# Low weight parts kept in the raw weights' own memory, seven prepared units, wider groups at a stage border and split modulation sums, in a two-block transformer kernel

### Which function is being tuned?

```python
def first_block(x, ...):
    u = rms_norm(x, attn_norm_g)
    h = x + hybrid_mixer(u, ...)       # differential attention, NSA attention, gates, w_out
    u = rms_norm(h, ffn_norm_g)
    h = h + (silu(u @ w_gate) * (u @ w_up)) @ w_down
    return rms_norm(h, final_norm_g)

def second_block(x, c, ...):
    mod = silu(c) @ w_ada + b_ada      # one row of 6 * 1024: the modulation
    sh1, sc1, gt1, sh2, sc2, gt2 = split(mod, 6)
    h = rms_norm(x, g_mix) * (1 + sc1) + sh1
    x = x + gt1 * mixer(h, ...)        # mLSTM in two directions, multiscale pooling
    h = rms_norm(x, g_ffn) * (1 + sc2) + sh2
    x = x + gt2 * (square(relu(h @ w_ff1)) @ w_ff2)
    return rms_norm(x, g_final)
```

### Which lines change?

The weights' low parts are written over the raw weights they come from, so their own buffer goes; the memory makes 7 slabs instead of 5 and 7 prepared units instead of 4, and a slab comes free when TensorE has used its last unit. The first two projections of the second mixer (`q2`, `gu0`) are one sequence of units whose first group has six units, as has the last group of `down1`. NSA items of the attention are opened two at a time. The modulation sum takes two single-pass matmuls, on a high and a low part made by ScalarE and VectorE, instead of a float32 one (all but the first). A small activation stands at the start of ScalarE's program, and at the end the gain is multiplied in before the norm's factor is known, with ScalarE scaling one half of the row and VectorE the other. Several `advance` counts move other work between units accordingly. The core of the diff (ScalarE's program has the counterparts of the moved steps):

```diff
-RAW_SLABS = 5
+RAW_SLABS = 7
 UNIT = 1024
 HID_OFFSET = 152
-SPLIT_UNITS = 4
+SPLIT_UNITS = 7
+TURN_UNITS = 4
+BORDER_UNITS = 6
...
+    def low(self, u):
+
+        a = u["at"] * u["n"]
+        return self.low_parts[:, self.slabs[u["slab"]]["slot"], a:a + u["kn"] * u["n"]]
+
     def groups(self, name):
 
         units, by = self.chunks[name], self.by[name]
-        rest = len(units) % by
-        return ([units[:rest]] if rest else []) + [units[i:i + by] for i in range(rest, len(units), by)]
+        if isinstance(by, int):
+            rest = len(units) % by
+            by = ([rest] if rest else []) + [by] * (len(units) // by)
+        ends = list(itertools.accumulate(by))
+        return [units[end - n:end] for n, end in zip(by, ends)]
...
-        raw = sb("raw_weights", [P, RAW_SLABS, SLAB])
+
+        with ExitStack() as place:
+            raw = sb("raw_weights", [P, RAW_SLABS, SLAB], stack=place)
+        low_parts = sb("weights_low", [P, RAW_SLABS, SLAB], F32R)
         high = sb("weights_high", [P, SPLIT_UNITS, UNIT], F32R)
-        low = sb("weights_low", [P, SPLIT_UNITS, UNIT], F32R)
...
-        ones = sb("ones", [P, P])
+        ones_r = sb("ones", [P, P], F32R)
+        ones = ones_r[:, :].bitcast(F32)
...
+        W.join("q2 gu0", ("q2", "gu0"), (BORDER_UNITS, 2 * TURN_UNITS - BORDER_UNITS))
...
+        def opened_at(n):
+
+            if n < FIRST_NSA:
+                return [n]
+            return [n, n + 1] if n < N_ITEMS and (n - FIRST_NSA) % G == 0 else []
...
             def ada_sum(i):
                 key = ("ada", i)
                 bank = fill_next(key, "aux")
-                pe.wait_ge(ada_rows, KD * (i + 1))
                 pe.wait_ge(ones_set, 1)
-                filled(key, te.matmul(bank.ap[:, :], ones[:, :], ada_acc[:, i % 2, :], start=True, stop=True))
+                if i == 0:
+                    pe.wait_ge(ada_rows, KD)
+                    filled(key, te.matmul(bank.ap[:, :], ones, ada_acc[:, 0, :], start=True, stop=True))
+                    return
+                pe.wait_ge(ada_low_done, i)
+                te.matmul(bank.ap[:, :], ones_r[:, :], ada_hl[:, 0, :], start=True, stop=False)
+                filled(key, te.matmul(bank.ap[:, :], ones_r[:, :], ada_hl[:, 1, :], start=False, stop=True))
 
             def turn_ffn(t, h):
...
-            chunk = products("q2", uT_h, uT_l, mix2_inputs, pairs[0])
+            finish(chunk)
+
+            chunk = products("q2 gu0", uT_h, uT_l, mix2_inputs, {"q2": pairs[0], "gu0": pairs[1]})
+            advance(chunk, 5)
+            turn_mix2(1, 0)
+            advance(chunk, 1)
+            turn_mix2(1, 1)
             advance(chunk, 3)
-            turn_mix2(1, 0)
-            advance(chunk, 1)
-            turn_mix2(1, 1)
-            advance(chunk, 2)
             turn_qk("q2", 0)
-            finish(chunk)
-
-            chunk = products("gu0", uT_h, uT_l, mix2_inputs, pairs[1])
-            advance(chunk, 2)
+            advance(chunk, 3)
             turn_qk("q2", 1)
             finish(chunk)
 
@@ -935,8 +967,6 @@
             filled("gate_rows", last)
             advance(chunk, 2)
             turn_qk("k2", 0)
-            advance(chunk, 1)
-            ada_sum(8)
             finish(chunk)
 
...
+            act.wait_ge(ones_set, 1)
+            sc.activation(PT[:, 2, 0:1], ones[:, 0:1], ACT.Copy)
...
+            highs(SPLIT_UNITS - TURN_UNITS)
...
-                if n < N_ITEMS:
-                    item_exp(n)
+                for m in opened_at(n):
+                    item_exp(m)
...
+            def ada_high(i):
+                act.wait_ge(ada_rows, KD * (i + 1))
+                full(("ada", i - 1))
+                sc.activation(ada_hl[:, 0, :], ada_acc[:, i % 2, :], ACT.Copy).then_inc(ada_high_done, 1)
...
+            def first_half(t):
+                act.wait_ge(x_weighted, t + 1)
+                act.wait_ge(inverse_rms, 5 * NT + t + 1)
+                y = xn[:, t, half(0)]
+                sc.activation(y, y, ACT.Copy, scale=rms_end[t]).then_inc(first_halves, 1)
...
-                    h, l = (part[:, at, 0:size].rearrange("p (k n) -> p k n", k=u["kn"]) for part in (high, low))
                     dve.wait_ge(unit_high, i + 1)
+                    h, l = (a.rearrange("p (k n) -> p k n", k=u["kn"]) for a in (high[:, at, 0:size], W.low(u)))
                     v.tensor_tensor(l, W.view(u["slab"])[:, u["at"]:u["at"] + u["kn"], :], h.bitcast(F32),
                                     ALU.subtract).then_inc(unit_low, 1)
                     n_lows[0] = i + 1
                     if u["ends_slab"]:
-                        W.slabs[u["slab"]]["freed"] = (unit_low, i + 1)
+                        W.slabs[u["slab"]]["freed"] = (steps, u["used"])
...
+            def ada_low(i):
+                dve.wait_ge(ada_high_done, i)
+                v.tensor_tensor(ada_hl[:, 1, :], ada_acc[:, i % 2, :], ada_hl[:, 0, :].bitcast(F32),
+                                ALU.subtract).then_inc(ada_low_done, 1)
...
-            chunk = walk_to_boundary("down1")
+            chunk = walk("down1", lows)
             four_rows(chunk, 7, 0)
             for t in range(NT):
                 both_gained(t, 0)
-            advance(chunk, 4)
+            advance(chunk, 5)
             for k in range(4, 8):
                 advance(chunk, 1)
                 ada_row(7, k)
-            advance(chunk, 7)
+            advance(chunk, 2)
+            ada_low(7)
+            advance(chunk, 2)
             down_added(1, 0)
             two_norms(0)
-            finish(chunk)
+            advance(chunk, 1)
+            split_u(("mix2", 0, 0), 0, 0)
+            split_u(("mix2", 0, 1), 0, 4)
+            advance(chunk, 1)
             down_added(1, 1)
-            split_u(("mix2", 0, 0), 0, 0)
-            lows()
-            split_u(("mix2", 0, 1), 0, 4)
-            lows(2)
-
-
-            chunk = walk("q2", lows)
-            advance(chunk, 1)
+            advance(chunk, 2)
             two_norms(1)
             advance(chunk, 1)
+            for k in range(2):
+                split_u(("mix2", 1, k), 1, 4 * k)
+            finish(chunk)
+
+
+            chunk = walk("q2 gu0", lows)
+            advance(chunk, 7)
             ada_row(8, 0)
             ada_row(8, 1)
-            for k in range(2):
-                advance(chunk, 1)
-                split_u(("mix2", 1, k), 1, 4 * k)
-                if k == 0:
-                    ada_row(8, 2)
-            advance(chunk, 1)
-            ada_row(8, 3)
-            finish(chunk)
+            for k in (2, 3):
+                advance(chunk, 2)
+                ada_row(8, k)
 
             def gates_of_mixer2(t):
                 dve.wait_ge(gate_bias_landed, 32)
@@ -2329,8 +2395,7 @@
                                                   ALU.mult, ALU.mult)
...
             split_u(("ffn2", 0, 0), 0, 0)
-            lows()
             split_u(("ffn2", 0, 1), 0, 4)
-            lows(2)
...
             split_u(("ffn2", 1, 1), 1, 4)
+            lows(2)
             relu_squared(0)
+            lows()
...
             def ff2_added(h, t):
+
                 gated_added("ff2_", h, t, 10, 6 * NT + NT * h + t + 1)
+                dve.wait_ge(final2_gain_landed, 16)
+                v.tensor_tensor(xn[:, t, half(h)], x[:, t, half(h)], row_a[:, half(h)], ALU.mult).then_inc(x_weighted, 1)
 
             def final_norm(t):
                 taken(("ff2_1", t))
                 variance(end_sums[t], rms_end[t])
                 dve.wait_ge(inverse_rms, n_variances[0])
-                dve.wait_ge(final2_gain_landed, 16)
-                for h in range(2):
-                    v.scalar_tensor_tensor(xn[:, t, half(h)], x[:, t, half(h)], rms_end[t], row_a[:, half(h)], ALU.mult,
-                                           ALU.mult).then_inc(result_done, 1)
+                dve.wait_ge(x_weighted, NT + t + 1)
+                y = xn[:, t, half(1)]
+                v.tensor_scalar(y, y, rms_end[t], None, ALU.mult).then_inc(second_halves, 1)
...
-                    sp.wait_ge(result_done, n_stored)
+                    sp.wait_ge((first_halves, second_halves)[h], t + 1)
...
-    nc = _bacc.Bacc("TRN2", target_bir_lowering=False, num_devices=1)
+    nc = _bacc.Bacc("TRN2", target_bir_lowering=False, num_devices=1, dynamic_dma_scratch_size=4096)
```

More of the change, by code:

```diff
@@ L1 @@
+import itertools
 from contextlib import ExitStack
@@ L56, with __init__ @@
 class WeightPlan:
-    def __init__(self, raw):
-        self.raw = raw
+    def __init__(self, raw, low_parts):
+        self.raw, self.low_parts = raw, low_parts
         self.slabs, self.units, self.chunks, self.by = [], [], {}, {}
@@ L67, in slab, with split @@
         return i
-    def split(self, name, w, c0, n, starts=None, before=None, by=SPLIT_UNITS):
+    def split(self, name, w, c0, n, starts=None, before=None, by=TURN_UNITS):
         rows = w.shape[0] // P
@@ L77, in split @@
             for k in range(0, kn, 2):
```

(101 more changed lines are left out.)

38 lines of the change are left out of this document (20 added, 18 removed).

### What does the profiler show before the change?

How to read it: one execution, slowest core, us unless ns; L and a number is a source line. 1 busy time by engine, 2 the same in 40 slices (tenths; PEclk the granted TensorE clock), 3 DMA queues, 4 the chain that set the end, 5 groups by cost and what they waited for, 6 DMA issues and landing times.

```text
span 730.1 us, 9291 instructions
## 1 busy us (share of the span) xinstructions
PE 699.6 (96%) x3572; PEld 575.4 (79%) x3572; DVE 521.8 (71%) x800; ACT 364.6 (50%) x604; POOL 58.3 (8%) x96
## 2 busy tenths in 40 slices
PE   8999999898999999999999979999989999999996
PEld 7877877666777888888988868898768888887885
DVE  5856665756787788787676686776987777774844
ACT  6554555456345545344545346553544655542541
POOL 2261100300001100000000030000110000000000
PEclk9999999999999999999999999999999999999999
DMA  8869723233347687694767868653545555548441
GB/s 304 302 209 322 262 81 109 66 116 115 118 181 271 241 304 287 228 329 154 276 211 259 293 166 287 196 197 150 181 151 181 187 174 175 172 172 316 149 169 58
DMA packets 78828, 148.20 MB, mean 203 GB/s; under 512 B 3516, under 2 KB 14064, under 8 KB 78656
## 3 DMA queue, kind: packets, MB, share of 16 engines
q1 hardware_dynamic: 76480, 142.85, 56.5%
q0 software_dynamic: 1744, 4.58, 2.2%
q10 hardware_dynamic: 560, 0.18, 0.1%
HBM read 146.55 MB, written 1.05 MB: 202 GB/s over the span
## 4 chain that ended last, share of the span: by engine, by line
PE 77%; DVE 12%; ACT 6%; issue 3%; DMA 1%; POOL 1%; ACTq 0%; SPq 0%; DVEq 0%
PE bank L484 19%; PE bank L486 19%; PE bank L485 19%; PE bank L512 7%; DVE weights_low L1796 6%; PE bank L514 4%; ACT weights_high L1161 3%; PE bank L536 2%; PE bank L841 1%; ACT rows_c_d L1376 1%; DVE ada_acc L2119 1%; DVE uT L1817 1%; DVE score_negmax L2018 1%; PE bank L982 1%; PE bank L962 1%
## 5 line engine op out<-in xcount | busy, mean ns | idle before, releaser
L1796 DVE TENSOR_TENSOR weights_low<-raw_weights,weights_high 128x1024 fp32r<-128x1024 f32 (+4 forms) x222 | 258.9, 1182 | 133.6 <-ACT weights_high L1161 131.7
L1161 ACT ACTIVATE weights_high<-raw_weights 128x1024 fp32r<-128x1024 f32 (+4 forms) x222 | 224.3, 1021 | 166.1 <-PE bank L486 122.3
L484 PE MATMUL bank<-weights_high,uT 128*128 128x512 f32 (+4 forms) x560 | 222.8, 398 | 11.1 <-DVE uT L1817 8.3
L486 PE MATMUL bank<-weights_low,uT 128*128 128x512 f32 (+4 forms) x560 | 211.9, 378 | 0.0
L485 PE MATMUL bank<-weights_high,uT 128*128 128x512 f32 (+4 forms) x560 | 211.5, 378 | 0.0
L484 PEld LDWEIGHTS bank<-weights_high,uT 128*128 128x128 f32 x560 | 106.5, 190 | 35.3 <-issue 15.1
L486 PEld LDWEIGHTS bank<-weights_low,uT 128*128 128x128 f32 x560 | 106.2, 190 | 19.6
L485 PEld LDWEIGHTS bank<-weights_high,uT 128*128 128x128 f32 x560 | 106.7, 190 | 17.4 <-issue 1.7
L484 PE MATMUL bank<-weights_high,hidden_high 128*128 128x512 f32 x216 | 85.9, 398 | 0.4 <-DVE weights_low L1796 0.4
L486 PE MATMUL bank<-weights_low,hidden_high 128*128 128x512 f32 x216 | 84.2, 390 | 0.0
L485 PE MATMUL bank<-weights_high,hidden_low 128*128 128x512 f32 x216 | 84.1, 389 | 0.0
(11 more groups left out here) (271 smaller groups left out, 621.2 us busy)
## 6 DMA issues: line engine op xcount, KB each, us to landing
raw_weights<-in_w_ff SPq DMA_DIRECT2D x32, 1024.0 KB, 5.2
raw_weights<-in_w_in SPq DMA_DIRECT2D x24, 1024.0 KB, 6.1
raw_weights<-in_w_ada SPq DMA_DIRECT2D x24, 1024.0 KB, 7.4
raw_weights<-in_w_gate SPq DMA_DIRECT2D x10, 1024.0 KB, 5.8
raw_weights<-in_w_up SPq DMA_DIRECT2D x10, 1024.0 KB, 5.4
raw_weights<-in_w_down SPq DMA_DIRECT2D x10, 1024.0 KB, 5.4
raw_weights<-in_w_out SPq DMA_DIRECT2D x8, 1024.0 KB, 5.1
raw_weights<-in_w_in SPq DMA_DIRECT2D x4, 528.0 KB, 6.5
```

Of the source, the lines that this page charges most:

```text
L484: te.matmul(dst, xh, wh, start=u["opens"] and j == 0, stop=False)
L486: last = te.matmul(dst, xh, wl, start=False, stop=u["closes"] and j == u["kn"] - 1)
L1161: sc.activation(high[:, at, 0:u["kn"] * u["n"]].rearrange("p (k n) -> p k n", k=u["kn"]), W.view(u["slab"])[:, u["at"]:u["at"] + u["kn"], ...
L1796: v.tensor_tensor(l, W.view(u["slab"])[:, u["at"]:u["at"] + u["kn"], :], h.bitcast(F32), ALU.subtract).then_inc(unit_low, 1)
```

### How long did it take before?

| | before |
|---|---|
| median of 3 runs, us | 730.92 (730.39 to 731.43) |
| the profiled execution, us | 731.45 |
| its span, us | 730.1 |
| TensorE busy (matmul), us | 699.6 (96%) |
| VectorE busy, us | 521.8 (71%) |
| ScalarE busy, us | 364.6 (50%) |
| HBM read, MB | 146.55 |
| mean granted clock of TensorE | 0.991 |

### What was predicted before the run?

TensorE, busy 96% of the span, sets the end. Savings of 4.0 + 2.5 + 1.5 + 4.5 + 0.8 + 0.7 = 14.0 us, less 3.0, give 11.0 net: 730.9 to 720.0 us, between 715.5 and 725.0.

### What happened to the run time?

The edit cost 5.2% of the run time.

The changed kernel takes 769.59 us (766.14 to 771.37, 6 runs), against 730.77 us of the kernel before in the same runs: a ratio of 1.0524, 95% interval 1.0494 to 1.0555. The forecast was 720.0 us.

A forecast was written before the change was run, and what follows sets the result against it.

The forecast's parts named there:

- The step that failed: Late stage borders: seven prepared units let VectorE defer its weight parts there; no size of its own.
- all new waits: In-order queues: shifted work opens some new waits and part of a removed gap returns; 3.0 us taken off.
- strongest way to slower: Modulation-row stretches: slabs free on TensorE's use load too late, taking back 14 us, giving 733 us; slower had chance 0.04.
- Sums: Modulation sums: two single-pass matmuls take 0.42 us where one sum took 0.86; eleven save 4.8 us, counted as 4.5.
- Exponentials in pairs: Attention items: opening NSA items in pairs and the deeper lead return 1.5 us of 4.5 us waited for exponentials.
- Start: Kernel start: the table load of 1.28 us leaves the chain, saving 0.8 us.
- End: Kernel end: two scalings in series become two on two engines, gain multiplied under the squares, saving 0.7 us.
- Borders: Stage borders: 4.0 us back at the second mixer, slow clock included, and 2.5 us ahead of the two feed-forward stages.

### Why was the prediction wrong?

**The main cause.** The kernel got 38.8 us slower because its weights were requested too shortly before their preparation was wanted. With six prepared units in place of seven, and the same order of work, the time is 731.2 us against 770.9 us. The weights part of the change alone (low parts over the raw weights, slabs free on TensorE's use) gives 761.0 us with seven units and 731.3 us with four; and with four units but five slabs instead of seven it gives 774.7 us. Slower transfers are not the cause: the kernel with the weights part alone and four units, which loses nothing, has its gate and up slabs landing in medians of 7.1 and 7.6 us, against 5.4 and 6.5 us in the changed kernel.

**The step that failed.** The prediction held seven units and seven slabs to be pure slack, with which VectorE could defer its parts at borders. Its sum had 3.0 us for all new waits, and late loads stood in a rival only. In their place came some 40 to 50 us (39.7 us between six and seven units, 49.2 us to the changed kernel with four units and the old borders). The prediction never set the two distances against each other. A slab is requested when the slab n places before is used; the high part is wanted when the unit m places before is used. In the feed-forward stage of the first block one slab in three is a modulation slab, so n slabs are 4n/3 units, and a weight slab has 4n/3 - m units of TensorE's work to land in. A unit of one row tile is 6 matmuls of 0.23 us, 1.4 us, and the medians of the loads from issue to landing were 5.0 to 7.7 us over these kernels.

| slabs held until use | units | 4n/3 - m, worked out | ScalarE waits for weights, us | time, us |
|---|---|---|---|---|
| 7 (weights part alone) | 7 | 2.3 | 97.8 | 761.0 |
| 5 (weights part alone) | 4 | 2.7 | 80.8 | 774.7 |
| 7 (all else changed too) | 6 | 3.3 | 15.2 | 731.2 |
| 7 (weights part alone) | 4 | 5.3 | none listed | 731.3 |

The slabs are used in the half of a group that computes the second row tile, four units in 5.4 us, and nothing is released in the other half. The table is an account that fits the four runs and not one that a run isolated. With five slabs TensorE also waited 31.8 us for low parts, since there the load is late even for its own use, so that kernel is the slowest.

The pause is why the seventh unit is a cliff, as the order of use in the program shows for the gate slab of the turn above. Its load was set off at 278.9 us, when the second unit of the gate group before had been used. With seven units its high part is wanted two uses later, 2.7 us, and ScalarE then stood idle for 5.54 us. With six units it is wanted three uses later, and the third lies behind the pause: 2.7 + 5.4 + 1.4 = 9.5 us, more than the 7.56 us of the landing. ScalarE's waits for gate slabs went from 31.5 us to none.

This gate slab was also held up by its place in the queue. The slab ahead of it is a modulation slab, and requests go out in order. Issues of the loads, and the last of VectorE's four steps on the modulation slab that had the gate slab's slot before, kernel after (start us, us, what):

```profile
249.41 0.37 SPq L2864 DMA_DIRECT2D raw_weights<-in_w_ada  x1
...
278.90 0.37 SPq L2864 DMA_DIRECT2D raw_weights<-in_w_ada  x1
279.32 0.51 SPq L2864 DMA_DIRECT2D raw_weights<-in_w_gate  x1
```

```profile
262.53 0.76 DVE ada_acc L2177
```

The gate slab goes into the slot seven places back, that of the modulation slab issued at 249.41. VectorE was done with it at 263.3, some 16 us before the gate slab was requested. What the queue waited for until 278.9 was the slot of the modulation slab in front, which TensorE still held. No run tried the two in the other order; it is an untested cure that would keep the seven units.

The kernel before held its five slabs only until the low parts were made, at four units ahead of use, so it had 4 x 5/3 = 6.7 units between request and want. The change gave two slabs more and took away more than they were worth, by holding them longer and by asking earlier.

**Why a late slab cost so much.** ScalarE and VectorE work in program order. The unit was wanted by TensorE only seven units later, but ScalarE stood at it, and behind it stood evictions, and on VectorE the modulation steps and norms that TensorE needed at once. So TensorE waited 12.7 us for the split modulation rows, 7.9 us for the gates and 9.2 us for the rotation (rope) of the projections, and 0.6 us for low weight parts. (A part of the 9.2 us is deep preparation itself and no load: the chain has four low parts in front of the rope, 3.30 us, three of them made only to reach seven units. This wait is 1.1 us with no extra part, 4.4 us with two and 9.2 us with three.) The split modulation sum made late loads dearer. From VectorE's last step to the sum's first matmul 0.14 us pass without the split and 1.5 us with it (0.64 us on ScalarE and 0.70 us on VectorE). With seven units TensorE waited 6.5 us for the sums in the kernel with the weights part alone, and 12.7 us in the changed one. So the other parts, which gain 11 us with four units, lose 9 us with seven (770 against 761 us); this is some 6 us of it, and the rest stays open. The waits of TensorE name the last link; the loads are found only by ScalarE's waits or in the chain.

**The clock.** After such waits matmuls ran at half speed. In the kernel after, chain of waits (start us, us, what), behind a wait for the modulation sum:

```profile
264.82 0.76 PE bank L873
265.58 0.43 PE bank L874
266.01 0.43 PE bank L512
...
271.57 0.23 PE bank L512
```

0.43 us a matmul is the lower of the two levels (1.2 GHz), 0.23 us the upper (2.4 GHz). The mean granted clock fell from 0.991 to 0.965, that is from 13 to 54 us at half clock; had TensorE been busy in all of the 41 us more, they would cost 20 us. Its busy time gives a closer bound: it grew by 8.5 us while the split sums took 3.5 us off it, so slow matmuls are at most some 12 us of the 38, and the waits themselves are the rest. The Trainium skill, page "TensorE: Matmul & The Clock Gate", section "HAM oscillation — how this bites in real kernels", describes matmul groups that start slow again because each had to wait for a load. This trace agrees, by the 0.43 us after the wait and the 0.23 us later.

**The rival named.** The prediction's strongest way to slower was that slabs come free on TensorE's use, so that loads start later and land too late in the stretches with modulation rows. It was given 14 us and a chance of 0.04 (and 733 us, where 720 + 14 make 734). It had the symptom and half of the mechanism: with the same release and four units the kernel takes 731.3 us and no load is late, so it is the deeper lead that turns later loads into late ones. The changed kernel stands 49.2 us above the 720.4 us of the same kernel with four units and the old borders; up to 10.8 us of that may be the border and not the loads. The price was guessed (a microsecond a slab), though landing times of 5.1 to 7.4 us stood in the profile of the kernel before.

**The gains that were forecast.** Those that were forecast without the borders, 7.5 us, were there, hidden below the loss, and came to 11 us: with four units and the old borders the kernel takes 720.4 us, against 731.3 us of the same kernel without the exponentials, sums and ends. That this is also the forecast of 720.0 us is luck: the forecast had 6.5 us of borders in it that this kernel does not have, and 3.0 us taken off.
- Sums: 4.5 us expected. A sum took 0.30 + 0.23 us in place of 0.86, and one period of the feed-forward stage 23.30 us in place of 23.62: 0.32 us each, 3.5 us for eleven. Two back-to-back matmuls were priced at 0.21 us each, from a window with 24 of them; here a matmul of this size takes 0.23 us in the chain, and the first of the two 0.30 us.
- Exponentials in pairs: 1.5 us expected. The second modulation sum starts at 254.1 us in the kernel without them and at 245.5 us in the one with them: 8.5 us gained, 0.6 of it at the start. The 3.8 us of waits for exponentials went, and the stretch from 120 to 160 us has 39.0 us of TensorE's work instead of 36.2. The row of waits undersized this term, since it names only the waits that ended on an exponential. A transpose of the attention's output (`ya`) moved in the same stretch, and was not told apart from the pairs; nor was the clock, 0.96 without and 1.00 with them in that stretch.
- Start: 0.8 us expected, first weight product at 9.21 us instead of 9.81, 0.6 us. The table load of 1.28 us went off the chain, but the load of the weights is there next.
- End: 0.7 us expected. From the last matmul to the last scaling 0.7 us was gained, and nothing at the finish, because both stores now start together behind the later scaling: from the last scaling's end to the end of the span 2.8 us, before 2.0 us.
- Borders: 6.5 us expected. Not shown. The group of six was not tried without its deep preparation. With six units it was part of a kernel that took 731.2 us, 10.8 us more than the one with four units and the old borders. TensorE's waits for `uT`, the split inputs, did fall there, from 6.5 to 3.4 us, but 5.8 us of waiting for the gates came in, and the chain there runs over a load of 5.65 us. Another 1.6 us stand at the very start of that trace (first weight product at 10.79 us against 9.21 us, behind the load of `x`). What of the rest is the border and what the late loads around it stays open.

### What carries over to other kernels?

A prefetch ring has two distances: how long before its use a buffer is requested, and how long before its use the first reader asks for it. Only their difference hides the load, and preparing further ahead shortens it; in-place reuse lengthens the hold and shortens it again. Count the buffers that other streams take out of the same ring, and set the difference against the landing time before raising either number. Look at the place of each request in the queue too: one whose buffer is long free can stand behind one whose buffer is not. When a stage that prepares data runs in order with other work, a late buffer is charged to that other work, so look for it in the waits of the preparing engine and not of the one that sets the end.

### What did the runs show of the hardware?

- Nothing points to bandwidth as the cause of the loss: the kernel after moved the same 148.20 MB at a mean of 193 GB/s, the kernel before at 203 GB/s, with stretches above 300 GB/s in both. Single loads of 1 MB landed in medians of 5.0 to 6.9 us in the kernel after and of 5.1 to 7.4 us in the kernel before. A load requested right behind another takes longer: a gate slab requested at 252.87 us landed in 5.05 us and the up slab requested 0.41 us behind it in 7.3 us, and the gate slab requested 0.42 us behind a modulation slab in 7.56 us.
- Writing the low part over the raw weights it is computed from costs nothing on VectorE: 1180 ns a unit, against 1182 ns into a buffer of its own.
- ScalarE's table load of 1.28 us is movable for one tiny activation ahead of the first data. The Trainium skill, page "ScalarE: Activation LUTs", section "What ACT_TABLE_LOAD costs", has about 1283 ns for the load, and about 1380 ns of drain beside it on a switch of sets. The trace agrees on the load; the first activation of the kernel before began 0.02 us behind it (load from 5.99 to 7.27 us, activation at 7.29), so no drain of that size shows at this first load.
